# Deriving semaphore waits from what earlier waits already imply, in a hybrid decoder layer

### What is the reference?

```python
h = rms_norm(x, norm1_w) * (1.0 + scale1) + shift1
proj = h @ w_in                                   # (B, T, 2832)
qkv = silu(causal_depthwise_conv(concat([gq, gk, gv]), conv_w))
L = A + eye                                       # A strictly lower, 64x64 per chunk and head
sol = triangular_solve(L, rhs)                    # u, w
def step(S, inp):                                 # scan over the chunks
    v_new = u_c - w_c @ S
    o = qd_c @ S + qk_c @ v_new
    S = S * dec_c + kd_c.T @ v_new
o_s = sliding_window_attention(q_s, k_s, v_s, sinks)
x = x + gate1 * (concat([o_g, o_s]) @ w_out)
x = x + gate2 * ((silu(h2 @ w_gate) * (h2 @ w_up)) @ w_down)
```

### What was edited?

`emit` walks all operations of all engines in program order, and keeps for each engine what it knows to be finished. When an operation waits for operation n of another engine, its engine also learns all that the other engine knew when it started its operation n. A wait for something already known is left out. The waits that stay are sorted by their value, highest first, so the one attached to the operation is the one of the smallest value; before, the order was that of a Python set. Waits for DMA semaphores teach nothing but themselves, and an engine does not know its own finished operations except through a wait.

```diff
+            allitems = sorted(((it["seq"], en, it) for en in ENGS for it in prog.q[en]), key=lambda t: t[0])
+            known = {en: {} for en in ENGS}
+            done_known = {}
+            for _, en, it in allitems:
+                kn = known[en]
+                keep = []
+                for key, val in sorted(it["waits"].items(), key=lambda kv: -kv[1]):
+                    if kn.get(key, 0) >= val:
+                        continue
+                    keep.append((key, val))
+                    kn[key] = val
+                    if key[0] == "c":
+                        for k2, v2 in done_known.get((key[1], val), {}).items():
+                            if kn.get(k2, 0) < v2:
+                                kn[k2] = v2
+                it["waits2"] = keep
+                if it["cidx"] is not None:
+                    snap = dict(kn)
+                    snap[("c", en)] = it["cidx"]
+                    done_known[(en, it["cidx"])] = snap
+
             def run(engname, e):
                 seen = {}
                 for item in prog.q[engname]:
-                    pend = []
-                    for key, val in item["waits"].items():
-                        if seen.get(key, 0) >= val:
-                            continue
-                        pend.append((key, val))
-                        seen[key] = val
+                    pend = list(item["waits2"])
                     attach = None
                     if ATTACH_WAITS and pend and item["fn"] is not None and item["dma"] is None:
                         attach = pend.pop()
```

More of the change, by code:

```diff
@@ L47, in __init__ @@
         self.ncomp = {e: 0 for e in ENGS}
+        self.seq = 0
     def _deps(self, r, w):
@@ L91, in op @@
         node = ("c", eng, idx)
-        self.q[eng].append(dict(fn=fn, waits=self._waits(deps, eng), dma=None, line=_caller_line()))
+        self.seq += 1
+        self.q[eng].append(dict(fn=fn, waits=self._waits(deps, eng), dma=None, line=_caller_line(), seq=self.seq, cidx=idx + 1))
         self._record(node, r, w)
@@ L106, in dma @@
             waits[key] = max(waits.get(key, 0), 16 * use)
-        self.q[eng].append(dict(fn=fn, waits=waits, dma=(slot, use), line=_caller_line()))
+        self.seq += 1
+        self.q[eng].append(dict(fn=fn, waits=waits, dma=(slot, use), line=_caller_line(), seq=self.seq, cidx=None))
         self._record(node, r, w)
@@ L120, in barrier @@
             w = {k: v for k, v in waits.items() if not (k[0] == "c" and k[1] == e)}
-            self.q[e].append(dict(fn=None, waits=w, dma=None))
+            self.seq += 1
+            self.q[e].append(dict(fn=None, waits=w, dma=None, seq=self.seq, cidx=None))
     def emit(self, nc, final_wait_eng="sp"):
```

### What does the profiler show before the change?

One profiled execution on the slowest core, in us unless ns is written; L12 is line 12 of the kernel. 1 busy time (PEld: TensorE's weight loads), 2 busy tenths in 40 slices (PEclk: granted clock), 3 DMA queues, 4 the chain that ended last, 5 costly groups with the idle time before them and its releaser, 6 DMA issues.

```text
span 3141.1 us, 42740 instructions; the slowest of 8 cores (3127.8 to 3141.1 us)
## 1 busy us (share of the span) xinstructions
PE 1780.2 (57%) x17386; PEld 1076.5 (34%) x17386; DVE 1533.8 (49%) x3224; ACT 1079.8 (34%) x2359; POOL 101.5 (3%) x110
## 2 busy tenths in 40 slices
PE   1335554444455554544545454554545366999999
PEld 0023333333344333323334243323333122444444
DVE  1155565556456565647465565647465421232333
ACT  0034434443443343443443444443443254101110
POOL 1000000000000000000000000000000000420200
PEclk6555555555555556555565655555565566999999
DMA  8910000000000000000000000000000520530302
GB/s 135 146 36 15 15 1 14 15 15 1 15 15 1 14 1 14 1 14 1 8 7 1 14 1 14 1 14 1 8 1 1 145 56 14 121 55 13 54 28 81
DMA packets 40325, 86.84 MB, mean 28 GB/s; under 512 B 4672, under 2 KB 25280, under 8 KB 40000
## 3 DMA queue, kind: packets, MB, share of 16 engines
q0 software_dynamic: 22848, 29.92, 6.7%
q1 hardware_dynamic: 17280, 54.19, 5.3%
HBM read 105.63 MB, written 8.39 MB: 36 GB/s over the span
## 4 chain that ended last, share of the span: by engine, by line
PE 42%; DVE 31%; ACT 16%; DMA 5%; issue 4%; POOL 0%; DVEq 0%; ACTq 0%; SPq 0%; POOLq 0%
PE ps L185 36%; DVE arena L197 19%; ACT arena L193 9%; ACT arena L215 7%; PE ps L189 7%; DVE arena L207 7%; DMA arena<-w_in 3%; DVE arena L202 2%; DVE arena L219 2%; DMA arena<-w_ada 1%; DVE arena L211 1%; DMA arena<-w_out 1%; ACT L193 1%; DMA arena<-abias 0%; DVE arena L223 0%
## 5 line engine op out<-in xcount | busy, mean ns | idle before, releaser
L185 PE MATMUL ps<-arena 64*64 64x64 bf16 (+5 forms) x12936 | 1499.3, 298 | 785.9 <-DVE arena L197 300.6
L185 PEld LDWEIGHTS ps<-arena 64*64 64x64 bf16 (+4 forms) x12936 | 847.9, 139 | 1395.0 <-DVE arena L197 329.4
L215 ACT ACTIVATE arena<-ps 128x512 bf16<-128x512 bf16 (+6 forms) x822 | 456.8, 567 | 731.6 <-PE ps L189 388.4
L197 DVE TENSOR_TENSOR arena<-arena,ps 128x512 f32<-128x512 f32 (+3 forms) x536 | 362.8, 686 | 664.8 <-PE ps L185 664.0
L189 PE MATMUL ps<-arena 64*64 64x64 bf16 (+2 forms) x4450 | 299.6, 262 | 571.1 <-DVE arena L197 356.1
L197 DVE TENSOR_TENSOR arena<-arena 128x512 bf16<-128x512 bf16 (+8 forms) x978 | 566.3, 608 | 99.6 <-ACT arena L193 67.3
L193 ACT ACTIVATE arena<-arena 128x8 f32<-128x8 f32 (+7 forms) x870 | 290.7, 355 | 602.5 <-DVE arena L207 227.0
L189 PEld LDWEIGHTS ps<-arena 64*64 64x64 bf16 (+2 forms) x4450 | 230.6, 149 | 665.3 <-DVE arena L197 391.1
L197 DVE TENSOR_TENSOR arena<-ps,arena 128x512 f32<-128x512 f32 (+4 forms) x284 | 167.6, 597 | 254.7 <-PE ps L185 252.6
L207 DVE SCALAR_TENSOR_TENSOR arena<-arena 128x256 f32<-128x256 f32 (+2 forms) x498 | 243.2, 490 | 17.1
L193 ACT ACTIVATE arena<-ps 128x512 f32<-128x512 f32 (+1 forms) x104 | 62.1, 597 | 430.8 <-PE ps L185 430.8
(11 more groups left out here) (9 smaller groups left out, 30.6 us busy)
## 6 DMA issues: line engine op xcount, KB each, us to landing
arena<-xo SPq DMA_DIRECT2D x32, 512.0 KB, 6.3
arena<-w_ada POOLq DMA_DIRECT2D x12, 1024.0 KB, 19.7
arena<-w_down SPq DMA_DIRECT2D x22, 512.0 KB, 3.6
arena<-xp SPq DMA_DIRECT2D x16, 512.0 KB, 3.5
y<-arena SPq DMA_DIRECT2D x16, 512.0 KB, 2.6
arena<-w_in POOLq DMA_DIRECT2D x8, 708.0 KB, 8.3
arena<-w_out SPq DMA_DIRECT2D x8, 512.0 KB, 5.3
arena<-b_ada_b SPq DMA_DIRECT2D x12, 256.0 KB, 8.4
```

Of the source, the lines that this page charges most:

```text
L185: return lambda e: e.matmul(out, lhsT=lhsT, rhs=rhs, start=start, stop=stop)
L197: return lambda e: e.tensor_tensor(out=out, in0=in0, in1=in1, op=op)
L215: return lambda e: e.activation(out=out, in_=in_, func=AF.Copy)
```

### How fast was the old version?

| | |
|---|---|
| time, median of 2 runs | 3181.2 us (3143.93 to 3218.48) |
| time of the profiled execution | 3142.68 us |
| its span, slowest core | 3141.1 us |
| TensorE (PE) busy, 0 to 215 us | 62.0 us, granted clock 0.60 |
| 215 to 1,190 us | 487.5 us of 975, granted clock 0.56; VectorE 560.9 us |
| 1,190 to 2,640 us | 758.9 us of 1,450, granted clock 0.57; VectorE 776.0 us |
| 2,640 to 3,141 us | 471.8 us of 501, granted clock 0.98; VectorE 152.9 us |

### Did it help?

New time over old: 0.9913, so faster.

| | before | with the change |
|---|---|---|
| time, median | 3153.22 us (3138.35 to 3218.48) | 3121.82 us (3117.86 to 3216.03) |
| ratio, 95% interval | | 0.9913 (0.9886 to 0.994) |
| spans of the 8 cores in the profile | 3127.8 to 3141.1 us, median 3134.2 | 3088.2 to 3118.5 us, median 3114.9 |

The ratio is worth 27 us of 3143: faster by just under 1%, clear of the measurement's uncertainty and within 2%. It compares fast executions alone; the medians, 31 us apart, include slow ones, in which the cores of one die ran at a lower clock. The page of the profile after has these rows, to be held against the earlier trace rows; the columns are the same.

What follows compares the result with a forecast made beforehand. The prediction took a dependent chain through TensorE, VectorE and ScalarE to bound the middle stages; 370 pruned waits at 0.04 us, 15 us, off the profiled 3142.7 us gave 3128 us, range 3085 to 3165 us.

Steps and rivals of the forecast that it cites:

- What bounds the kernel: Middle stages: a chain of dependent operations passing between TensorE, VectorE and ScalarE, 89% work of these engines, 4% issue.
- How many waits go: Over all engines: at most 2275 instructions are waits, DMA issues and the like; half, some 1100, taken as pruned.
- a price for each wait that is already met: On the chain: about 370 pruned waits, already met, each save 0.04 us of instruction overhead, 15 us together.
- The way to the other side: At 900 handovers: sorting gives TensorE's late count its own instruction, 0.08 us each, 72 us added; slower by over 2%: 0.03.

### Why the time fell, and why the forecast was nearly right

The kernel became 0.9% faster (ratio 0.9913, interval 0.9886 to 0.994; 27 us of 3143) mainly because in the two middle stages (the state-only groups and the groups with full output) fewer operations were released by a wait that stood in an instruction of its own, with another wait behind it. Such an operation starts 82 to 93 ns after the release, that is after the last semaphore update it needs; with the releasing wait attached to the operation it starts after 22 to 24 ns. On one core these late starts of VectorE and ScalarE add up to 29.7 us of the middle stages before and 5.9 us after (on the profile's chain alone 17 and 5 us), and the stages fell by 16.5 us, from 2250.6 to 2234.1 us. That it is the place of the waits and not their number is shown by the kernel that keeps all of them and only puts the one that comes last at the end of the list: with 1023 more wait instructions than the change, its state-only stage took 884.3 us, against 885.5 with the change and 895.0 before, and its two middle stages 2227.6 us.

- **What bounds the kernel: right.** The forecast took a chain of dependent operations passing between TensorE, VectorE and ScalarE to set the middle stages. The busy time of VectorE and ScalarE did not change (1533.8 to 1532.2 us and 1079.8 us in both), and the stages became shorter when only the handovers did.
- **How many waits go: right.** About 1100 were taken to go; it was 1023.
- **The time: in the range.** 3128 us was forecast, 15 us less than before; the median was 3121.8 us, and the ratio is worth 27 us.
- **The step that failed: a price for each wait that is already met.** The forecast took the gain to be the overhead of waits that are already met, 0.04 us for each of 370 on the chain. Met waits cost nothing that can be seen: with the releasing wait attached VectorE starts 23 ns after the release whether no, one or two wait instructions stand ahead, between ScalarE operations that follow closely the start moves by 3 ns, and with every wait instruction in place and only their order changed the kernel took 0.9895 of the time before (0.9797 to 0.9992). The forecast read the right row (0.02 us of wait instruction with 0.02 and 0.04 us of issue time around it) but read it as the price of a wait; it is the price of one wait standing behind the releasing one, 60 to 70 ns. That the size came out near is luck: 370 met waits at 0.04 us were assumed, and what went were 362 late starts of one core, at 0.071 us each (25.8 us / 362), many of them off the chain.
- **The way to the other side: real, but off the path.** The forecast's rival was that sorting by value puts TensorE's high count, often the last to come, into an instruction of its own, at 900 handovers and 72 us more. Sorting does make late starts: with all waits kept and sorted, late starts grew from 45.7 to 61.7 us. But the middle stages grew by 2.5 us only, and after pruning most of what is left (12.9 of 19.9 us) stands in the output projection and feed-forward, where TensorE is busy most of the time; attaching the right wait there as well gave nothing (669.9 us for that part against 669.8).
- **By engine.** In the stage that carries only the state, giving ScalarE its old waits back costs 5.8 of the 9.5 us gained, giving VectorE its own back 3.7 us. In the stage with full output it cannot be split this way: with ScalarE's old waits that stage was 5.5 us shorter than with the change, for a reason that was not found. What TensorE's own late starts gave (3.0 us of the middle stages before, 0.4 after) was not tried alone.
- **Not explained by waits:** about 7 us of the mean core's 23.5 us, 5.4 of it in the output projection and feed-forward, where two cores had full clock for longer.

The Trainium skill, VectorE: DVE Perf Modes, section "The DRAIN you can't avoid", reports for a row of copies that a semaphore after each operation costs nothing extra. The traces here agree only for waits that are long met: VectorE operations that follow closely start 82 to 83 ns before the recorded end of the one in front, with an attached wait or without. Where the attached wait is for the operation just in front on VectorE, the start comes 35 ns after that end (1052 places on core 4 before), some 118 ns later; there the measurement differs.

### What carries over to other kernels?

Where an operation waits for several semaphores, what matters is which wait is attached to it: the one that comes last must be, and the others stood ahead of it at no cost that these traces show. Pruning helped here by leaving a single wait, which is then attached; sorting waits by their counts says nothing of which comes last, whereas the trace does: a wait instruction of an engine's queue between two issue pieces of the chain marks a place where the last wait is not the attached one. Add up the late starts in each stage apart: in the output projection and feed-forward, where TensorE was busy for 572 of 676 us, taking most of them away gained nothing (669.9 us against 669.8).

### What was not expected of the hardware?

- A wait instruction that ends last delays VectorE's next operation by some 70 ns when one wait stands behind it and by 138 ns (161 against 23) with two. On ScalarE it is 60 ns for one, on TensorE's weight loads 53 to 63 ns.
- The spans of the cores spread far more than the waits explain. In one execution of the changed kernel they went from 3088.2 us at a mean clock of 0.652 to 3118.5 us at 0.643, with the same program; about 25 of the 30 us lay in the output projection and feed-forward, for which the one core had its full clock for 567 us and the other for 529 us.
